# Expert loop: first and last pair written out, bias products after the first up product, count of further pairs loaded ahead

**Profiler page.** The page is one execution under the profiler, slowest core; times in us unless marked ns, Lnnn a source line. Parts: engine busy times, 40 slices in busy tenths (PEclk is TensorE's granted clock), DMA queues, the critical chain, the costliest instruction groups (busy, mean ns, idle before and its releaser), DMA issues.

```text
span 2561.7 us, 33062 instructions
## 1 busy us (share of the span) xinstructions
PE 2346.1 (92%) x13528; PEld 1578.7 (62%) x13528; DVE 973.2 (38%) x1592; ACT 824.0 (32%) x1254; POOL 61.8 (2%) x34
## 2 busy tenths in 40 slices
PE   6989889999999977699999998999999999999996
PEld 4944777886888967689889786333333334333332
DVE  5466444343342486656553765111111111111112
ACT  4367433232242455535444662111111111111111
POOL 0000000000000024100000000000000000000000
PEclk8999999999999989899999997999999999999998
DMA  9287054322221300235555254999999999999993
GB/s 340 75 292 226 1 181 142 121 99 99 82 99 66 132 1 1 99 99 188 180 179 200 76 136 197 380 433 432 432 427 428 431 433 420 427 415 426 433 430 165
DMA packets 133294, 603.64 MB, mean 236 GB/s; under 512 B 5728, under 2 KB 51040, under 8 KB 116672
## 3 DMA queue, kind: packets, MB, share of 16 engines
q1 hardware_dynamic: 133184, 602.10, 59.9%
HBM read 601.03 MB, written 1.05 MB: 235 GB/s over the span
## 4 chain that ended last, share of the span: by engine, by line
PE 74%; DMA 11%; ACT 8%; DVE 5%; issue 2%; SPq 0%; ACTq 0%; DVEq 0%
PE bank L991 72%; DMA arena<-in_b_up 10%; ACT arena L1884 1%; DMA ring<-in_ada_w 1%; ACT modp L1659 1%; ACT w_high L2093 0%; ACT arena L2248 0%; ACT arena L2162 0%; ACT wide_p L2150 0%; ACT w_split L1725 0%; PE bank L1216 0%; PE bank L1578 0%; DVE last_sums L2653 0%; DMA ring<-in_ffn_w_up 0%; DVE arena L2714 0%
## 5 line engine op out<-in xcount | busy, mean ns | idle before, releaser
L991 PE MATMUL bank<-arena 128*64 128x512 f32 (+6 forms) x2272 | 446.3, 499 | 93.6 <-ACTq L782 29.0
L991 PEld LDWEIGHTS bank<-arena 128*64 128x64 f32 (+2 forms) x2272 | 206.1, 165 | 280.5 <-issue 194.2
L991 PE MATMUL bank<-hT_high,w_split 128*128 128x512 f32 (+1 forms) x1408 | 346.5, 337 | 2.5 <-DVE hT_low L2315 2.4
L991 PE MATMUL bank<-ring,arena 128*64 128x512 f32 (+1 forms) x1120 | 270.4, 598 | 0.8 <-DMA arena<-in_b_gate 0.2
L991 PEld LDWEIGHTS bank<-hT_high,w_split 128*128 128x128 f32 x1408 | 242.1, 190 | 31.4 <-issue 2.8
L991 PE MATMUL bank<-up_w,arena 128*64 128x512 f32 x1024 | 238.1, 619 | 17.4 <-DMA arena<-in_b_up 17.4
L991 PE MATMUL bank<-hT_low,w_split 128*128 128x512 f32 (+1 forms) x704 | 236.6, 336 | 0.0
L2991 DVE TENSOR_SCALAR arena<-bank 128x512 f32<-128x512 f32 x32 | 22.1, 692 | 551.2 <-PE bank L991 551.2
L991 PEld LDWEIGHTS bank<-ring,arena 128*64 128x64 f32 (+1 forms) x1120 | 102.8, 143 | 163.0 <-issue 155.7
L991 PEld LDWEIGHTS bank<-up_w,arena 128*64 128x64 f32 x1024 | 79.1, 142 | 175.1 <-issue 175.1
L991 PEld LDWEIGHTS bank<-hT_low,w_split 128*128 128x128 f32 x704 | 133.7, 190 | 14.6 <-issue 1.0
(11 more groups left out here) (419 smaller groups left out, 4130.1 us busy)
## 6 DMA issues: line engine op xcount, KB each, us to landing
ring<-in_w_gate SPq DMA_DIRECT2D x32, 4096.0 KB
up_w<-in_w_up SPq DMA_DIRECT2D x32, 4096.0 KB
arena<-in_w_down SPq DMA_DIRECT2D x64, 2048.0 KB, 14.8
ring<-in_ada_w SPq DMA_DIRECT2D x24, 2048.0 KB, 8.4
ring<-in_ffn_w_up SPq DMA_DIRECT2D x44, 1024.0 KB, 7.7
ring<-in_w_in SPq DMA_DIRECT2D x11, 2048.0 KB, 7.9
ring<-in_ffn_w_down SPq DMA_DIRECT2D x10, 2048.0 KB, 7.7
ring<-in_hgrn_w_in SPq DMA_DIRECT2D x10, 2048.0 KB, 7.9
```

Of the source, the lines that this page charges most:

```text
L991: return pe.matmul(o, l, r, start=start, stop=stop)
```

**Starting point.**

| | us |
|---|---|
| median of 3 runs | 2568.39 (2563.03 to 2570.52) |
| the profiled execution's own time | 2563.64 |
| its span | 2561.7 |
| PE busy (share of the span) | 2346.1 (92%) |
| DVE busy | 973.2 (38%) |
| ACT busy | 824.0 (32%) |

**Task.**

```python
def moe_ffn(y, router_w, router_b, w_gate, b_gate, w_up, b_up, w_down, b_down):
    logits = (yf @ router_w + router_b).astype(jnp.float32)
    top_val, top_idx = lax.top_k(logits, TOP_K)
    gates = jax.nn.softmax(top_val, axis=-1)
...
    def expert_block(args):
        xb, e = args
        gt = xb @ w_gate[e] + b_gate[e]
        up = xb @ w_up[e] + b_up[e]
        gt = jnp.minimum(gt, SWIGLU_LIMIT)
        up = jnp.clip(up, -SWIGLU_LIMIT, SWIGLU_LIMIT)
        hdn = gt * jax.nn.sigmoid(SWIGLU_ALPHA * gt) * (up + 1.0)
        return hdn @ w_down[e] + b_down[e]
...
    contrib = ys[dest] * gates.reshape(-1)[order][:, None].astype(ys.dtype)
    out = jax.ops.segment_sum(contrib, tok, num_segments=n_tok)

x = layer_norm(DEEPNORM_ALPHA * x + mix, ln1_g[l], ln1_b[l])
ffn = moe_ffn(x, ...)
x = layer_norm(DEEPNORM_ALPHA * x + ffn, ln2_g[l], ln2_b[l])
```

**Modification.** The bias products move from ahead of the first gate product to behind the first up product, in the place of that pair's first `combine`. The transposes of the gates go to a sum bank. The first pair (on PE) and the last pair (on PE, ACT and DVE) are written out of the loop; the last has no gather, no copy of one and no selection. Each engine loads the count of further pairs ahead of the last pair, and the further pairs' semaphore counts are one lower. ACT runs a small square root ahead of each of the two stages of layer norm. The table of ranks, choices and gates takes the choices and gates before the ranks are there, and a memset of `selgT` is left out. In the diff, the adjusted counts of the further pairs are cut.

```diff
@@ -842,9 +842,12 @@
 
             return eng.value_load(fari[0:1, bass.ds(j, 1)], min_val=0, max_val=E - 1)
 
-        def further(eng, body):
-
-            n = eng.value_load(npairs[0:1, 0:1], min_val=0, max_val=ITEMS // 2)
+        def far_count(eng):
+
+            return eng.value_load(npairs[0:1, 0:1], min_val=0, max_val=ITEMS // 2)
+
+        def further(eng, n, body):
+
             with eng.If(n > 0):
                 with eng.Fori(0, n) as p:
                     body(p)
@@ -862,7 +865,7 @@
                 for q in range(2):
                     expert_units(sp, far_item(sp, 2 * p + q), 2 * p + q + E)
 
-            further(sp, far_units)
+            further(sp, far_count(sp), far_units)
             for t in XS:
                 sp.wait_ge(out_ready, 2 * t + 2)
                 sp.dma_start(out[0, t * P:(t + 1) * P, :], xr[:, t, :]).then_inc(stored, 16)
...
@@ -1588,13 +1591,24 @@
                                k == 0, k == KC - 1)
                 m.then_inc(gd_ready, 1)
 
-            def pair(p):
+            def biases():
+                pe.wait_ge(gateT_ready, 1)
+                pe.wait_ge(bd_landed, 16)
+                for t in XS:
+                    for h in range(2):
+                        mm(SUM[t][h][:, :], gateT[0:E, t * P:(t + 1) * P], down_bias[:, h * 512:(h + 1) * 512], True,
+                           False)
+
+            def pair(p, first=False, last=False):
                 i = 2 * p
                 pe.wait_ge(xg_ready, 2 * (p + 1))
                 projected(i, 0, BG, 0, 0, gate_landed, gg_ready)
                 pe.wait_ge(yg_ready, i + 1)
                 projected(i, 0, BU, 2, 32, up_landed, gu_ready)
-                combine(1)
+                if first:
+                    biases()
+                else:
+                    combine(1)
                 pe.wait_ge(selg_ready, 4 * (p + 1))
                 turn_sel()
                 turn_hidden(i)
...
@@ -1602,9 +1616,10 @@
                 projected(i + 1, 1, BG, 0, 0, gate_landed, gg_ready)
                 pe.wait_ge(yg_ready, i + 2)
                 projected(i + 1, 1, BU, 2, 32, up_landed, gu_ready)
-                pe.wait_ge(sel_ready, 4 * (p + 2))
                 pe.wait_ge(selgT_ready, p + 1)
-                gather()
+                if not last:
+                    pe.wait_ge(sel_ready, 4 * (p + 2))
+                    gather()
                 combine(0)
                 turn_hidden(i + 1)
                 down(i + 1)
@@ -1614,23 +1629,21 @@
             gather()
             pe.wait_ge(gates_ready, 1)
             for t in XS:
-                m = pe.transpose(BG[0:E, t * P:(t + 1) * P], gate[:, t, :], ident)
+                m = pe.transpose(SUM[0][0][0:E, t * P:(t + 1) * P], gate[:, t, :], ident)
             m.then_inc(gate_closed_t, 1)
-            pe.wait_ge(gateT_ready, 1)
-            pe.wait_ge(bd_landed, 16)
-            for t in XS:
-                for h in range(2):
-                    mm(SUM[t][h][:, :], gateT[0:E, t * P:(t + 1) * P], down_bias[:, h * 512:(h + 1) * 512], True, False)
-            with pe.Fori(0, E // 2) as p:
+            pair(0, first=True)
+            with pe.Fori(1, E // 2 - 1) as p:
                 pair(p)
+            pe.wait_ge(rank_ready, 1)
+            far_pairs = far_count(pe)
+            pair(E // 2 - 1, last=True)
             pe.wait_ge(yg_ready, E + 1)
-            pe.wait_ge(rank_ready, 1)
 
             def far_pair(p):
                 n = E // 2 + p
-                pe.wait_ge(sel_ready, 4 * (n + 2))
+                pe.wait_ge(sel_ready, 4 * (n + 1))
                 gather()
-                pe.wait_ge(xg_ready, 2 * (n + 2))
+                pe.wait_ge(xg_ready, 2 * (n + 1))
                 for q in range(2):
                     i = 2 * p + q + E
                     projected(i, q, BG, 0, 0, gate_landed, gg_ready)
...
@@ -2212,6 +2225,10 @@
                 do(act.activation(junk, acc[:, t, :], ACT.Square, bias=st[:, 2:3], accum_out=st[:, 3:4]))
                 do(act.activation(st[:, 3:4], st[:, 3:4], ACT.Sqrt, bias=C("eps5")[:, 0:1], scale=1.0 / D), std_ready)
 
+            def root_table():
+
+                do(act.activation(tst[:, 8:9], C("eps5"), ACT.Sqrt))
+
             def take_y(t):
 
                 for h in range(2):
@@ -2220,6 +2237,7 @@
                                       ps[:, :].rearrange("p (k q) -> p k q", k=4), ACT.Copy), F)
                 signal(hT_ready)
 
+            root_table()
             for t in XS:
                 ln_sum(t)
                 ln_var(t)
...
@@ -2250,28 +2268,31 @@
                 act.wait_ge(gd_ready, i + 1)
                 act.activation(yg[:, :], PS[1][:, :], ACT.Copy).then_inc(yg_ready, 1)
 
-            def pair(p):
+            def pair(p, last=False):
                 i = 2 * p
                 gate_sigmoid(i)
                 act.wait_ge(gt_ready, p + 1)
                 take_sel()
                 take_item(i)
                 gate_sigmoid(i + 1)
-                act.wait_ge(gx_ready, p + 2)
-                take_gather()
+                if not last:
+                    act.wait_ge(gx_ready, p + 2)
+                    take_gather()
                 take_item(i + 1)
 
             act.wait_ge(gx_ready, 1)
             take_gather()
             act.wait_ge(gate_closed_t, 1)
-            act.activation(gateT[0:E, :], PS[0][0:E, 0:256], ACT.Copy).then_inc(gateT_ready, 1)
-            with act.Fori(0, E // 2) as p:
+            act.activation(gateT[0:E, :], PS[4][0:E, 0:256], ACT.Copy).then_inc(gateT_ready, 1)
+            with act.Fori(0, E // 2 - 1) as p:
                 pair(p)
             act.wait_ge(rank_ready, 1)
+            far_pairs = far_count(act)
+            pair(E // 2 - 1, last=True)
 
             def far_pair(p):
                 n = E // 2 + p
-                act.wait_ge(gx_ready, n + 2)
+                act.wait_ge(gx_ready, n + 1)
                 take_gather()
                 gate_sigmoid(2 * p + E)
                 act.wait_ge(gt_ready, n + 1)
...
@@ -2280,7 +2301,8 @@
                 gate_sigmoid(2 * p + 1 + E)
                 take_item(2 * p + 1 + E)
 
-            further(act, far_pair)
+            further(act, far_pairs, far_pair)
+            root_table()
             for t in XS:
                 ln_sum(t)
             for t in XS:
@@ -2927,7 +2949,6 @@
                     do(STT(out=o, in0=o, scalar=st[:, 3:4], in1=gb[:, g + 1, cut], op0=ALU.mult, op1=ALU.add), after)
 
             do(dve.memset(lgx[:, :, :], -3e38))
-            do(dve.memset(selgT[:, :, :, :], 0.0))
             do(dve.memset(yg[:, :], 0.0), yg_ready)
             do(dve.memset(table[:, :, :], 0.0))
             dve.wait_ge(ln_landed, 64)
...
@@ -2953,10 +2974,11 @@
             do(dve.tensor_reduce(tst[:, 2:4], gate[:, :, :], AX, ALU.add))
             do(dve.reciprocal(tst[:, 2:4], tst[:, 2:4]))
             do(TT(gate[:, :, :], gate[:, :, :], tst[:, 2:4].unsqueeze(2).broadcast_to((P, 2, E)), ALU.mult), gates_ready)
+            for j, v in enumerate((chosen, gate)):
+                do(dve.tensor_copy(table[:, 0:E, 2 * j + 2:2 * j + 4], v[:, 0:2, :].rearrange("p t e -> p e t")))
             ps = take(("rank",))
+            do(dve.tensor_copy(table[:, 0:E, 0:2], ps[:, 0:2 * E].rearrange("p (t e) -> p e t", t=2)))
             do(dve.tensor_copy(rank[:, :, :], ps[:, 0:3 * E].rearrange("p (t e) -> p t e", t=3)), F)
-            for j, v in enumerate((rank, chosen, gate)):
-                do(dve.tensor_copy(table[:, 0:E, 2 * j:2 * j + 2], v[:, 0:2, :].rearrange("p t e -> p e t")))
 
             LINKS = 5
 
...
@@ -2997,17 +3019,19 @@
                     scalar=1.0, in1=hm[:, :].rearrange("p (q c) -> p q c", c=4), op0=ALU.add, op1=ALU.mult)\
                     .then_inc(hh_ready, 1)
 
-            def pair(p):
+            def pair(p, last=False):
                 i = 2 * p
                 link, n = chain(LINK0 + p * LINKS)
                 hidden(i, link)
-                dve.wait_ge(gx_ready, p + 1)
-                link(dve.tensor_copy(cur[:, :, :], table[:, bass.ds(i + 2, 2), :]))
-                select_tokens()
+                if not last:
+                    dve.wait_ge(gx_ready, p + 1)
+                    link(dve.tensor_copy(cur[:, :, :], table[:, bass.ds(i + 2, 2), :]))
+                    select_tokens()
                 hidden(i + 1, link)
-                dve.wait_ge(gt_ready, p + 1)
-                select_gates()
-                assert n[0] == LINKS
+                if not last:
+                    dve.wait_ge(gt_ready, p + 1)
+                    select_gates()
+                assert n[0] == LINKS - last
 
             link, n = chain(0)
             link(dve.tensor_copy(cur[:, :, :], table[:, 0:2, :]))
@@ -3035,15 +3059,17 @@
             do(dve.tensor_reduce(far[:, 2, ITEMS:ITEMS + 1], far[:, 2, 0:ITEMS // 2], AX, ALU.add))
             do(dve.tensor_copy(npairs, far[:, 2, ITEMS:ITEMS + 1]), rank_ready)
 
-            with dve.Fori(0, E // 2) as p:
```

(19 more changed lines are left out.)

**Estimate beforehand.** The DMA engines, full in the long middle, were taken as the bound, so only an earlier start and the serial tail count: 5.0 us plus 5.4 us, 10.4 us in all, from 2568.4 to about 2558 us, range 2551 to 2564.

**Outcome.** About level: a run takes 0.41% less time than it did.

The changed kernel took 2555.52 us (median of 8 runs, 2547.03 to 2564.58), the kernel before 2567.59 us in the same runs (8 runs, 2562.30 to 2570.52). The ratio of the two is 0.9959, with a 95% interval of 0.9947 to 0.9971: 0.41% less, or 10.5 us, between 7.4 and 13.6. The medians differ by 12.1 us.

The account below looks back on a forecast made before the run.

Parts of the forecast that it names:

- 5.0 us at the start of the expert stage: Start sum: 3.3 us from the moved biases, 1.28 from the first normalization's table load, about 0.4 from earlier table filling.
- 5.4 us at its end: Tail sum: gather 3.84 us, table load 1.28, count's load 2 off the gap, less 1.7 charged for a stall.
- its two smaller terms: Tail: 1.28 us for the last square root's table load; 2 us for the count's load, less 1.7 charged.
- 3.7 were counted: Way to the second expert's gate load: 3.3 us saved from the moved biases, about 0.4 from earlier table filling.
- That the middle is bound by the DMA engines, and that its schedule is set at its start: Expert loop: DMA busy share 1.00 at 428 GB/s; an earlier first gate product moves the whole stream, work saved inside does not.
- That 3.3 of the 6.1 us of the bias products are saved ahead of the gate product, which inherits their slow clock: Before the first gate product: 6.09 us of biases leave, but the gate product inherits slow time, so 3.3 us count.
- That the biases cost the up side nothing, since they take the place of a combine: Behind the first up product: moved biases replace a combine, so their claimed cost there is nothing.
- That the two table loads are worth 1.28 us each: First normalization and last square root: each table load leaves the chain, claimed to save 1.28 us each.
- The 0.4 us counted for the earlier filling: Routing: filling two thirds of the table ahead of the ranks saves about 0.4 us.
- That the load of the count is 2 us of the gap ahead of the last combine, and costs 1.7 us at its new place: Tail: 2 of PE's 5.16 us idle go with the load; stall and loop exit ahead of the last pair cost 1.7.
- 0.3 forecast: Tail, count's load: 2 us off the gap before the final combine, set against 1.7 us charged ahead of the last pair.
- The gather's 3.84 us: Tail: the gather after the last up product goes, 3.84 us, all ahead of the last transposes.

**Why the prediction came out right, and where it did not.**

The forecast was 2558 us, or 10.4 us less than before; measured were 2555.5 us, and 10.5 us less by the ratio of the runs. The forecast counted 5.0 us at the start of the expert stage and 5.4 us at its end, and the traces show 5.3 and 5.1. The second sum holds mainly for the reason given, the gather, while its two smaller terms were off and partly cancelled. The first sum holds only by luck, as two errors cancelled: the way to the second expert's gate load fell by 9.6 us where 3.7 were counted, and 5.1 us were lost behind it where nothing was counted.

**The cause of the gain.** Two things, of about equal size. The gather behind the last up product is gone: from that product's start to the end it is 41.4 us and was 46.5, and with the last pair written out alone the kernel took 0.9980 of its time, 5.1 us less. And the first gate product ends sooner after routing, because the bias products no longer stand ahead of it and it runs at the full clock. So the stream of weights, which fills the DMA engines from there on, starts sooner: from the router's rank products to the issue of the second expert's gate load it was 29.7 us and is 20.1. Of these 9.6 us, 5.1 are lost again within 28 us of that issue, in a hole that the moved bias products open in the stream. The first normalization adds 0.75 us.

**That the middle is bound by the DMA engines, and that its schedule is set at its start: right.** In three traces whose second expert's loads keep the engines full, the last up product starts 908.6 us (last pair alone) and 908.3 us (table work alone, and biases left out) after that gate load's issue, as before the change (908.6). With 1.7 us more of products ahead of the first down product it was 1.7 us more (910.0 against 908.3). Nothing in 900 us of loop took it back.

**That 3.3 of the 6.1 us of the bias products are saved ahead of the gate product, which inherits their slow clock: wrong.** With the biases moved alone, the way to the gate load's issue fell by 8.9 us: the gate product started 6.3 us sooner and took 7.09 us instead of 9.73. It ran at the full clock: the slow stretch goes with the bias products, not with the time since routing. In the kernel before the clock rises to its upper level near 1587.4 us, stays there until 1590.8, 1.1 us into the bias products, and is then at the lower level for 10 us, under the rest of the bias products and the first 5 us of the gate product. Where the biases stood behind the up product, the fall moved with them, 2.1 us (changed kernel) and 2.4 us (biases moved alone) into them. Where they were left out, there was none. The products put in their place differed in their rows and worked on zeros, so what it is in the bias products that goes with the fall is not separated.

**That the biases cost the up side nothing, since they take the place of a combine: wrong, and the step that matters most.** They took 5.12 us there and the combine 1.99, and the low clock under and behind them stretched the first down product from 7.09 to 9.34 us. The down load of the second expert waits for that product. It was issued 24.9 us after the gate load instead of 18.7; the gate and up loads ahead of it had landed by then, and the DMA engines fell to 184 and 248 GB/s in two windows of 6 us, with 2 us in which they moved nothing. As they are full from there on, 5.1 us of the gain were gone for good. With the biases left out altogether there was no hole, 913.6 us were 908.3, and the kernel took 0.9937 of the time before (0.9915 to 0.9959, which overlaps the changed kernel's 0.9947 to 0.9971, so here the traces decide and not the times). The same PE time without them, a combine done twice, gave 910.0 without a fall of the clock. So of the 5.3 us between 913.6 and 908.3, 1.7 are the price of the time that the biases need at the full clock, and some 3.6 go with the low clock. Even the smaller part is unhidden, as the down load has next to no margin. By estimate the gate and up loads ahead of it, 4096 KB each, take 19.5 us at the 430 GB/s of the loop, and it was issued 18.7 us after the first of them, which leaves 0.8 us. The combine done twice left less: the load was issued 1.7 us later, and 1.7 us were lost.

Why the biases take so long even at the full clock can be read from the rows. Eight bias products took 3.69 us where the clock was full, eight of a combine 1.99. By the kernel's text a combine's products come in twos, on rows 0 to 63 and 64 to 127 of the array, while the bias products all use the same 32 rows; the durations fit products that overlap in the one case and follow one another in the other. The Trainium skill says in "TensorE: Matmul & The Clock Gate", section "Why this matters for your kernels", that a product over 32 rows takes as long as one over 128, and that products run at once when each lies in a row group of its own. The trace agrees with both parts: 3.69 against 1.99 us for the second, and for the first the gather's products over 128 rows, with a quarter of the columns, at 0.12 us each (3.84 us for 32) against 0.46 us for a bias product. Why the clock falls in or right behind the bias products is not shown: with the gather's 32 products right ahead of them they ran without a fall.

**That the two table loads are worth 1.28 us each: too large.** With the table work alone (the small square roots ahead of both norms, and the table filled earlier) the two norms gave 0.75 and 0.63 us; other work then ended last. The 0.4 us counted for the earlier filling were right (0.43). The Trainium skill puts a switch of tables at about 2.66 us, of which 1.28 are the load and the rest a drain ("ScalarE: Activation LUTs", section "What ACT_TABLE_LOAD costs"). Every trace here shows the load as 1.28 us too, and taking it off the chain was worth about half of that. Alone, however, that work made the kernel 6.4 us faster (4.1 to 8.7). Its one trace has 3.6 us of this in the clock, which stayed at the upper level through the bias products and was at the lower for some 3.4 us under the gate product, and not for 10. Why it recovered sooner is open: the gather had only moved by 0.43 us. In the whole change this gain is not to be had again, since the gate product no longer stands behind the biases. By this reading it is also why the parts do not add up: alone they gave 3.4, 5.1 and 6.4 us, 14.9 in all, and together 10.5.

**That the load of the count is 2 us of the gap ahead of the last combine, and costs 1.7 us at its new place: wrong in both.** The gap went from 5.16 to 4.43 us in the changed kernel and to 4.51 with the last pair alone, and ahead of the last pair PE shows no stall. What fills the other 4.4 us was not tried. The two errors nearly cancel (0.3 forecast, 0.7 found). The gather's 3.84 us were nearly right: the stretch from the last up product's start to the end of the last down product went from 23.9 to 20.3 us.

**What to carry to other kernels.**

Where a transfer stream is full for the rest of the run, look at each load near its start and ask by how much its issue precedes the end of the loads ahead of it. Here that margin was under 1 us, and work moved to "a free place" on PE opened a hole that a later stretch of 900 us did not close. A product's price depends on what stands around it: compare the rows that it uses, and the clock of the stretch, before setting one group of eight products equal to another. And measure between events of one trace: in the whole spans the changed kernel's profile was the longer one.

**What was not expected of the hardware.**

TensorE's granted clock fell from its upper level (2.4 GHz) to its lower (1.2 GHz) while PE was busy without a gap: in the changed kernel it fell at about 1617.6 us, 2.1 us into the bias products, after 18 us of unbroken gate, up and bias products, and stayed low until about 1627.9. The same products with a gather ahead of them ran at the full clock throughout. In the five traces that have them earlier the low stretch lasted 10 us four times and 3.4 us once. What decides between them is open.
